# Reordering the beginning and the end of a decoder-layer kernel, with the sample tile's down products taken with stationary weights

### Which function is being tuned?

```
def block(x, pool_ctx, pos, run_mlstm, norm1, w_in, b_gate, w_pool, pool_scale, head_gain, w_out, norm2, w_up, w_down):
    u, q, k, v, o, ig, lf = mixer_inputs(x, norm1, w_in, b_gate)   # rmsnorm(x) @ w_in, 1024 -> 2568
    u_ext = concatenate([pool_ctx, u])                             # pooling needs 15 earlier rows
    pool_out = pool_mix(u_ext, pos, w_pool, pool_scale)
    h, mstate = run_mlstm(q, k, v, ig, lf)                         # chunked, state C, n, m
    x = x + mixer_output(pool_out, h, o, head_gain, w_out)
    x = x + square(relu(rmsnorm(x, norm2) @ w_up)) @ w_down        # 1024 -> 4096 -> 1024
    return x, u_ext[-15:], mstate
# for prompt and sample; then y = rmsnorm(x, norm_f), and the new states
```

### Which lines change?

In the beginning: ScalarE takes a small Exp ahead of its first wait; the sample's gates go ahead of tile 0's transposes; ScalarE's norm of tile 1 goes ahead of tile 0's softplus, and that of tile 2 ahead of the three `o` exponentials, with its transposes between two `o` products; the load of the pooling state (`spool`) is issued later, and GpSimd instead of ScalarE copies the new rows into it. In slot 13 (`S_SLOT`) the sample's output gating moves from the end of slot 12 into the slot, one fill group changes its place, and a tile's pooling product is earlier; the decays of tile 15 are later; a ring of store buffers has one more buffer (`ast5`). In the last stage the sample's down products have `w_down` as the stationary operand: 256 matmuls of 64 columns into PS[0], a copy, and 8 transposes behind the first half of the next tile. The last tile's norm and store are split in halves.

```diff
+
+N_S = DOWN.index(SAMP)
+D_SEQ = [(n, h) for n in range(17) for h in range(2)]
+D_SEQ.remove((N_S + 1, 0))
+D_SEQ.insert(2 * N_S, (N_S + 1, 0))
+ND = {k: n for n, k in enumerate(D_SEQ)}
...
+    elif _t == S_SLOT:
+        FILL[_t] = {'g': 2, 'u': 1, 'k': 1, 'mh': 0, 'out': 0, 'tr': 2, 'x2': 0}
...
             te.wait_ge(S('pset'), PSET['ident_bf'])
             xn_tr('xn', SAMP, 80)
-            xn_tr('xn', 0, 128)
             te.wait_ge(S('pset'), PSET['wgb'])
             gates(SAMP)
+            xn_tr('xn', 0, 128)
             fm('k', SAMP)
             gates(0)
             fm('k', 0)
...
             filled_m(ins, 'den', SAMP)
             tm('o', SAMP)
             tm('o', 0)
+            xn_tr('xn', 2, 128)
             tm('o', 1)
-            xn_tr('xn', 2, 128)
...
+            def sample_down(n):
+                av = a_view(n)
+                te.wait_ge(S('aT%d' % (n % 3)), 16 * (n // 3 + (n % 3 == 2)))
+                te.wait_ge(S('cs_drained'), 15)
+                for c in range(8):
+                    for f in range(32):
+                        ins = te.matmul(PS[0][:, c * 64:(c + 1) * 64], lhsT=wdn[f // 4][:, f % 4, c * 128:(c + 1) * 128],
+                                        rhs=av[:, f, :], start=f == 0, stop=f == 31)
+                ins.then_inc(S('sd_filled'), 1)
...
+            for n, half in D_SEQ:
+                if (n, half) == (N_S + 1, 0):
+                    sample_down(N_S)
                 t = DOWN[n]
                 rows_ = 64 if t == SAMP else 128
                 av = a_view(n)
...
+                d = ND[(n, half)]
+                b = PS[2 + d % 4]
+                if d >= 4:
+                    te.wait_ge(S('d_drained'), d - 3)
+                if t == SAMP:
+                    te.wait_ge(S('sd_copied'), 1)
+                    for c in range(4):
+                        ins = te.transpose(out=b[0:64, c * 128:(c + 1) * 128], in_=sdT[:, half * 4 + c, :], identity=ident_f[:])
+                    ins.then_inc(S('d_filled'), 1)
...
+            own(A(hj[0:1, 0, 0:1], ident_bf[0:1, 0:1], AF.Exp)._wait_ge(S('pset'), PSET['ident_bf']))
             se.wait_ge(S('xs_in'), 16)
             se.wait_ge(S('meta_in'), 16)
             norm(xt[3][0:80, :], st1, 80, 0)
             norm1(0)
             softplus(SAMP)
+            norm1(1)
             softplus(0)
-            norm1(1)
             softplus(1)
...
-            se.wait_ge(S('spool_in'), 16)
-            Us4 = Us[:].rearrange("p (g j) i -> p g j i", g=4)
-            for g in range(4):
-                ins = A(Us4[:, g, :, 15:19], uS[:, g, 0:64].rearrange("p (j t) -> p j t", t=4), AF.Copy)
-            ins.then_inc(S('us_ready'), 1)
+            A(uSs[:].rearrange("p (g t) -> p g t", g=4), uS[:, :, 0:64], AF.Copy).then_inc(S('us_copy'), 1)
...
             u_evict(1)
+            norm1(2)
             o_exp(SAMP)
             o_exp(0)
             o_exp(1)
             o_gate(0)
-            norm1(2)
...
+                if n == 16:
+                    break
+                se.wait_ge(S('d_drained'), ND[(n, 1)] + 1)
...
+            xl = xt[18 % 4]
+            se.wait_ge(S('d_drained'), ND[(16, 0)] + 1)
+            A(junk[:, 0:512], xl[:, 0:512], AF.Square, accum_out=s_[:, 0:1]).then_inc(S('sq0'), 1)
+            se.wait_ge(S('d_drained'), ND[(16, 1)] + 1)
+            own(A(junk[:, 512:1024], xl[:, 512:1024], AF.Square, accum_out=s_[:, 3:4]))
+            se.wait_ge(S('xg'), 2)
+            own(after_own(A(s_[:, 1:2], s_[:, 3:4], AF.Ln, scale=1.0 / D, bias=s_[:, 2:3])))
+            after_own(A(s_[:, 1:2], s_[:, 1:2], AF.Exp, scale=-0.5)).then_inc(S('frstd'), 1)
+            A(xl[:, 0:512], xl[:, 0:512], AF.Copy, scale=s_[:, 1:2])._wait_ge(S('frstd'), 17).then_inc(S('y0_ready'), 1)
+            se.wait_ge(S('y0_ready'), 1)
+            se.dma_start(out=yp[128 * DOWN[16]:128 * DOWN[16] + 128, 0:512], in_=xl[:, 0:512]).then_inc(S('y_last'), 16)
...
             xnt(SAMP)
+            gate_in(SAMP)
             xnt(0)
-            gate_in(SAMP)
             k_evict(SAMP)
             gate_in(0)
             k_evict(0)
             xnt(1)
             gate_in(1)
+            gate_samp()
             k_evict(1)
-            gate_samp()
...
+            xnt(2)
             ve.wait_ge(S('us_sums'), 1)
...
-            xnt(2)
...
+                if t == S_SLOT:
+                    ve.wait_ge(S('hrstd'), ssq_of(SAMP))
+                    samp(tt(W[:, 8:12], W[:, 8:12], W[:, 0:4], ALU.mult), 's3')
+                    ve.wait_ge(S('og_ready'), 3)
+                    ve.wait_ge(S('t1_filled'), N1[('mh', S_SLOT - 1)] + 1)
+                    ve.wait_ge(S('samp'), SD['s3'])
+                    for h in range(4):
+                        hc = slice(h * 128, (h + 1) * 128)
+                        samp(stt(mixh[0:64, hc], numX[:, h, :], W[:, 8 + h:9 + h], ogs[:, hc], ALU.mult, ALU.mult), 'mh%d' % h)
...
-                if t == S_SLOT - 1:
-                    ve.wait_ge(S('hrstd'), ssq_of(SAMP))
...
-            for n in range(17):
+            for n, half in D_SEQ:
...
+                if (n, half) == (N_S + 1, 0):
+                    ve.wait_ge(S('sd_filled'), 1)
+                    ve.tensor_copy(out=sdT[:].rearrange("p c t -> p (c t)"), in_=PS[0][:]).then_inc(S('sd_copied'), 1)
...
+                if (n, half) == (16, 0):
+                    s_ = stf[n % 2]
+                    ve.wait_ge(S('sq0'), 1)
+                    ve.tensor_scalar(out=s_[:, 2:3], in0=s_[:, 0:1], scalar1=1.0 / D, scalar2=EPS, op0=ALU.mult, op1=ALU.add).then_inc(S('xg'), 1)
+                    tt(xh, xh, gfB[:, 0:512], ALU.mult).then_inc(S('xg'), 1)
...
+                if n == 16:
+                    ve.wait_ge(S('frstd'), n + 1)
+                    stt(xh, xh, stf[n % 2][:, 1:2], gfB[:, 512:1024], ALU.mult, ALU.mult).then_inc(S('y_ready'), 1)
+                    break
...
+            ge.wait_ge(S('us_copy'), 1)
+            ge.wait_ge(S('spool_in'), 16)
+            ge.tensor_copy(out=Us[:, :, 15:19], in_=uSs[:].rearrange("p (a t) -> p a t", t=4)).then_inc(S('us_ready'), 1)
             ge.wait_ge(S('us_ready'), 1)
...
-            sy.wait_ge(S('w_in_v'), 16)
-            dma(Us[:].rearrange("p a b -> p (a b)"), spool, 'spool_in')
...
             sy.wait_ge(S('w_in_u'), 16)
+            x_load(2)
             dma(hgB[:], head_gain.partition_broadcast(128), 'hgB_in')
-            x_load(2)
+            dma(Us[:].rearrange("p a b -> p (a b)"), spool, 'spool_in')
...
+                    c0 = 512 if n == 16 else 0
+                    dma(yp[128 * t:128 * t + 128, c0:], xt[(n + 2) % 4][:, c0:], 'y_out%d' % (n % 4))
```

More of the change, by code:

```diff
@@ L38 @@
     A_SEQ += ([('g', _n), ('u', _n)] if _in else []) + [('pool', SAMP if _s else _t)] + ([('q', _n)] if _in else [])
-    A_SEQ += ([('out0', SAMP), ('out1', SAMP)] if _s else []) + ([('k', _n), ('v', _n)] if _in else [])
+    A_SEQ += ([('out0', SAMP), ('out1', SAMP), ('pool', _t)] if _s else []) + ([('k', _n), ('v', _n)] if _in else [])
     A_SEQ += [('c0', _t - 3)] if _t in C0_SLOTS else []
-    A_SEQ += ([('pool', _t)] if _s else []) + ([('o', _n)] if _in else []) + [('out0', _t), ('out1', _t)]
+    A_SEQ += ([('o', _n)] if _in else []) + [('out0', _t), ('out1', _t)]
     M_SEQ += [(_w, _t) for _w in ('qk', 'n01', 'n23', 'c01', 'c23')] + ([('nv', SAMP), ('nt', SAMP)] if _t == S_SLOT - 1 else [])
@@ L117 @@
 LATE_STORE = 46
-RING = [i % 2 for i in range(LATE_STORE)] + [2, 3, 4, 0, 1, 2, 4, 0, 1, 4, 0, 1, 4, 0]
+RING = [i % 2 for i in range(LATE_STORE)] + [2, 3, 4, 0, 1, 2, 4, 5, 0, 1, 4, 5, 0, 1]
 def uses(b, i):
@@ L253, in build_nc @@
         kTs = sb("kTs", [128, 4, 80], BF16, at=e5 + 4864)
-        rowsS = sb("rowsS", [4, 5, 128], at=off["xn2T1"]); den8 = sb("den8", [64, 8], at=e5 + 7104)
+        rowsS = sb("rowsS", [4, 5, 128], at=off["xn2T1"]); den8 = sb("den8", [64, 8], at=e5 + 7104); uSs = sb("uSs", [128, 256], at=e5 + 7136)
         pb = ((mix_base + 63) // 64) * 64
-        ast += [sb("ast%d" % (2 + i), [128, 2, 4, 128], BF16, at=off[w]) for i, w in enumerate(('xnT0', 'xnT1', 'C0b'))]
+        ast += [sb("ast%d" % (2 + i), [128, 2, 4, 128], BF16, at=off[w]) for i, w in enumerate(('xnT0', 'xnT1', 'C0b', 'og0'))]
         wdn = [sb("wdn%d" % u, [128, 4, D], BF16, at=(off['wk'], off['wv'], off['wq'], off['wu'], off['wo'], pb, off['w_out_sb'],
@@ L263, in build_nc @@
         gfB = sb("gfB", [128, D], at=off['wup0'] + 3 * 4096); junk = sb("junk", [128, D], BF16, at=off['wup2'])
+        sdT = sb("sdT", [128, 8, 64], at=off['wup3'])
         kz = [sb("kz%d" % i, [64, 4, 128], BF16, at=off['wup2'] + 2048 + 1024 * i) for i in range(2)]
@@ L612, in pe_program @@
                     out_proj(SAMP)
+                    pool_mm(t)
                 if n < NT:
@@ L620, in pe_program @@
                 fill(t, 'k')
-                if t == S_SLOT:
-                    pool_mm(t)
                 mixh_tr(t)
@@ L656, in pe_program @@
                 av = a_view(n)
[L657 to L661, removed]
```

(47 more changed lines are left out.)

### Where does the old version spend its time?

One profiled execution on the slowest core, in us unless ns is written; L12 is line 12 of the kernel. 1 busy time (PEld: TensorE's weight loads), 2 busy tenths in 40 slices (PEclk: granted clock), 3 DMA queues, 4 the chain that ended last, 5 costly groups with the idle time before them and its releaser, 6 DMA issues.

```text
span 832.6 us, 18907 instructions; the slowest of 8 cores (825.9 to 832.6 us)
## 1 busy us (share of the span) xinstructions
PE 762.9 (92%) x6607; PEld 528.8 (64%) x6659; DVE 402.3 (48%) x899; ACT 357.0 (43%) x884; POOL 174.3 (21%) x227
## 2 busy tenths in 40 slices
PE   2888779999999999999999888989999999999996
PEld 2666557786786786786787666778544444444442
DVE  1556754665665665665666645533213324231212
ACT  3356665656556656566657455433101010010101
POOL 4064442033023023033023042112101011000000
PEclk9798999999999999999999999989999999999999
DMA  9998899253343342341331249989434758353511
GB/s 166 180 177 136 145 166 169 71 115 70 74 115 67 76 116 68 76 115 54 77 103 53 53 104 138 183 138 189 153 127 144 238 200 251 142 188 129 153 74 51
DMA packets 65548, 104.97 MB, mean 126 GB/s; under 512 B 23200, under 2 KB 38496, under 8 KB 63664
## 3 DMA queue, kind: packets, MB, share of 16 engines
q1 hardware_dynamic: 51344, 77.32, 32.2%
q0 software_dynamic: 13824, 26.35, 22.7%
q10 hardware_dynamic: 288, 0.08, 0.1%
HBM read 93.38 MB, written 36.70 MB: 156 GB/s over the span
## 4 chain that ended last, share of the span: by engine, by line
PE 81%; DVE 5%; issue 5%; ACT 4%; DMA 3%; DVEq 0%; ACTq 0%; SPq 0%
PE B L669 28%; PE B L363 24%; PE B L336 9%; PE B L489 7%; PE B L347 6%; PE B L317 2%; DMA aTd<-ast 2%; ACT xn L683 1%; DMA xt<-xp 1%; PE B L370 1%; PE B L325 1%; ACT Dt L683 1%; ACT rr L683 1%; PE B L650 1%; PE B L403 0%
## 5 line engine op out<-in xcount | busy, mean ns | idle before, releaser
L363 PE MATMUL B<-xn2T,wup 128*128 128x256 bf16 x2048 | 240.8, 274 | 8.4 <-ACT rr L683 5.9
L669 PE MATMUL B<-wdn,aTl 128*128 128x512 bf16 (+1 forms) x1066 | 234.9, 379 | 1.4 <-issue 0.3
L363 PEld LDWEIGHTS B<-xn2T,wup 128*128 128x128 bf16 x2048 | 197.5, 98 | 38.6 <-issue 11.7
L669 PEld LDWEIGHTS B<-wdn,aTl 128*128 128x128 bf16 (+1 forms) x1088 | 106.5, 99 | 126.5 <-issue 0.4
L1002 DVE TENSOR_TENSOR ast<-rr 128x512 bf16<-128x512 f32 x116 | 96.6, 838 | 123.2 <-ACT rr L683 117.4
L1002 DVE TENSOR_TENSOR xt<-xt,B 128x512 f32<-128x512 f32 (+1 forms) x68 | 46.6, 686 | 187.7 <-PE B L669 149.7
L683 ACT ACTIVATE rr<-B 128x512 f32<-128x512 f32 x132 | 78.2, 595 | 126.5 <-PE B L363 117.7
L683 ACT ACTIVATE junk<-xt 128x1024 bf16<-128x1024 f32 (+1 forms) x17 | 18.0, 1057 | 214.5 <-DVE xt L1002 214.5
L489 PE MATMUL B<-w_out_sb,mixT 128*128 128x512 bf16 (+1 forms) x258 | 62.1, 386 | 6.7 <-issue 2.7
L1442 POOL TENSOR_SCALAR_AFFINE_SELECT Dt<-Dt 128x512 f32<-128x512 f32 x16 | 10.5, 655 | 227.7 <-ACT Dt L683 209.3
L489 PEld LDWEIGHTS B<-w_out_sb,mixT 128*128 128x128 bf16 (+1 forms) x272 | 26.0, 100 | 41.8 <-issue 14.7
(11 more groups left out here) (222 smaller groups left out, 927.8 us busy)
## 6 DMA issues: line engine op xcount, KB each, us to landing
aTd<-ast SPq DMA_DIRECT2D x56, 256.0 KB, 3.0
aTl<-aTd SPq DMA_DIRECT2D x14, 1024.0 KB, 6.9
xt<-xp SPq DMA_DIRECT2D x16, 512.0 KB, 5.7
wup<-w_up POOLq DMA_DIRECT2D x8, 1024.0 KB, 21.9
wdn<-w_down POOLq DMA_DIRECT2D x32, 256.0 KB, 9.7
yp<-xt SPq DMA_DIRECT2D x16, 512.0 KB, 6.0
x2d<-xt SPq DMA_DIRECT2D x14, 512.0 KB, 3.2
xt<-x2d SPq DMA_DIRECT2D x14, 512.0 KB, 8.2
```

The lines of the kernel that those rows point to most:

```text
L363: ins = te.matmul(b[:, hf * 256:(hf + 1) * 256], lhsT=wup[f // 4][:, k, (f % 4) * 128:(f % 4 + 1) * 128], rhs=xn2T[g % 2][:, k, :], start= ...
L669: ins = te.matmul(b[0:rows_, :], lhsT=av[:, f, 0:rows_], rhs=wdn[f // 4][:, f % 4, half * 512:(half + 1) * 512], start=f == 0, stop=f == 31)
```

### How long did it take before?

| what | before |
|---|---|
| median of 3 runs | 834.81 us (832.42 to 835.26) |
| the profiled execution, its own time | 833.72 us |
| its span, slowest core (core 4) | 832.6 us |
| spans of the 8 cores | 825.9 to 832.6 us |
| granted TensorE clock, by core | 0.979 to 0.988 |
| PE busy | 762.9 us (92%) |
| VectorE (DVE) busy | 402.3 us (48%) |
| ScalarE (ACT) busy | 357.0 us (43%) |
| GpSimd (POOL) busy | 174.3 us (21%) |

### What did the forecast say?

TensorE was taken to bound the kernel, busy 92% of the span with 81% of the chain of waits. The terms summed as 834.8 - 5.5 - 1.5 + 3 = 830.8 us, with 826 to 835 us 8 times in 10.

### Faster or slower?

The edit saved 0.6% of the run time.

The changed kernel takes 828.52 us (median of 11 runs) against 833.88 us for the kernel before (median of 11 runs). The ratio is 0.994, 95% interval 0.9924 to 0.9957: 0.006 x 833.88 = 5.0 us faster, between 3.6 and 6.3. The spans of the 8 cores went from 825.9 to 832.6 us down to 819.3 to 824.4 us.

The account below looks back on a forecast made before the run.

Parts of the forecast that it names:

- Slot 13 is worth little: Slot 13 of the loop: its edits were expected to gain little; no time was put on them in the sum.
- The beginning: Start of the kernel: TensorE's two idle times for ScalarE's norm, 7.1 us together, should shrink; gain taken as 5.5 us.
- both of ScalarE's norms: Before tile 1's and tile 2's transposes: norms issued earlier should remove TensorE waits of 2.3 and 4.8 us.
- VectorE's and GpSimd's chains: Loop's first slots hang on these chains, so some of the beginning's 7.1 us is lost, leaving 5.5.
- The sample's down products: Last stage: 256 products with stationary weights, transposes, new idleness and lower clock take about 17 us for 14: plus 3.
- The new wait for the bank PS[0]: Last stage: the sample's products wait for PS[0]'s 15th state product to be drained, 4.4 us of new TensorE idleness.
- 41 ns each: Sample's down products: time per product, from an 80-column product (1.31/32), giving 10.5 us for 256.
- 1 more for a lower clock: Sample's down products: a lower clock behind the new idleness may cost 1 us more.
- The end: Last tile: square (1.16 us) and scaling (1.28 us) by halves each cost about half, store half as large; gain 1.5 us.
- the halved store: End of the kernel: the last store is half as large, part of the 1.5 us gain.

### Why was the prediction right, and for which wrong reasons?

**The main cause of the 5.0 us is the reordering of slots 13 to 15 together with a sixth store buffer.** Those edits alone took the kernel before from 834.43 to 827.48 us, ratio 0.9919 (0.9892 to 0.9946). With the slots reordered and five buffers the ratio was 0.9995, with six buffers and the old order 0.9992: neither half shows a gain that can be told from noise, the two together give all.

The reordering shortens slots 12 to 15 by 5.4 us on the median core (92.0 to 86.6) and brings the eight cores, which took 91.0 to 97.2 us there, to 86.6 to 86.7. Waits of TensorE are the larger part of it (on core 4 they are 4.8 of 7.6 us), and the rest goes with the clock, which was 0.90 between 455 and 490 us on three of the eight cores before and is 1.00 on all after.

With five buffers the stretch behind grows by 6.2 us (194.56 to 200.71), because a square of VectorE waits for the landing of the store of what its buffer held, and that landing does not come sooner: on the eight cores the square ran at 535.0 to 542.9 us before, after 1.9 to 5.7 us of waiting, and at 535.8 to 543.6 with the slots reordered, after 6.3 to 11.8. With six buffers, 1.8 of the 5.4 us come back when the part stands alone and 1.2 in the whole change. What is left on the median core is less than the 6.8 us of the kernel's time, which is that of its slowest core. Which of the reordering's edits are needed beside the sixth buffer was not run.

The forecast of 830.8 us against 834.8 was a gain of 4.0 us, and 5.0 were measured. The total was near by luck: the terms were not, and their errors cancelled.

- "Slot 13 is worth little" is the step that failed: the term was put at nothing, and slots 12 to 15 gave 5.4 us on the median core. No row of that stage was read; TensorE's busy tenths of 8 between 458 and 562 us on the page before pointed to it. Before, TensorE stood there (on core 4) for 2.84 us behind VectorE's gating of the sample's heads, 1.99 us behind tile 13's pooling copy, and 2.45 us behind 2.2 us of decays that ScalarE took ahead of a relu. The new order took the first and the third away and put two waits, of 0.97 and 0.74 us, in the place of the second. The buffer ring, on which the gain turned out to depend, is not in the forecast at all.
- The beginning was taken for 5.5 us, and alone it measured a ratio of 0.9974 (0.9955 to 0.9993), 2.2 us. The mechanism was right up to the loop: both of ScalarE's norms were hidden, and TensorE came to tile 0's scores 8.7 us earlier (56.22 instead of 64.94, slowest core against slowest core). Then it waited 8.29 us, so that its next products came at 65.57 instead of 67.71, 2.1 us earlier (1.7 in the median of the eight cores). VectorE first had to make four pooling differences from GpSimd's sums. These sums ended only 2.8 us earlier (60.43 instead of 63.24), and the differences took 3.9 us instead of 1.6, because three of them now ran beside GpSimd's products, 1.29 us each instead of 0.21. The forecast had said that some of the gain would be lost in VectorE's and GpSimd's chains and allowed 1.6 of 7.1 us; it was about 5. That these two things set it is read from the traces of the whole change and of the beginning alone; no kernel was run with the differences made later, or with GpSimd's products behind them.
- A clock that falls behind a wait made the cores differ. In the 14 us from 66 to 80 us, behind the beginning's 8.29 us wait, the granted clock was 0.53 and 0.56, near the lower of its two levels (1.2 and 2.4 GHz), on cores 3 and 5, which after the change are the two slowest (823.3 and 824.4 us). On the six others it was 0.80 to 0.92, and before the change 0.74 to 0.87 on all eight, so the longer wait did not cost more clock on most cores. In the last stage it did on all: TensorE's new wait of 4.51 us was followed by a granted clock of 0.79 to 0.89 between 718 and 734 us on the eight cores, where it was 1.00 before. The Trainium skill ("TensorE: Matmul & The Clock Gate", "What's actually happening") says that the clock falls to 1.2 GHz after idleness; the trace agrees in the last stage.
- The sample's down products were taken for plus 3 us, and the last stage up to the last matmul grew by 1.0 (by 0.7 when it stood alone). The new wait for the bank PS[0] came as forecast, 4.51 us for 4.4. The products were over-sized at 41 ns each, from an 80-column product of the beginning: 10.5 us and 1 more for a lower clock were forecast, and on the eight cores the 256 products took 8.9 to 10.3 us with the low clock in them. The following two answers show them in the change, on core 2 and core 5 (us, PE busy and count, the other engines, granted clock, DMA share, GB/s):

```profile
726.00:730.00 4.00, 4.00 (x144) 4.00 (x141) 0.00 (x0) 0.00 (x0) 0.00 (x0) 1.00 0.02 4
```

```profile
726.00:730.00 4.00, 4.00 (x79) 4.00 (x77) 0.00 (x0) 0.00 (x0) 0.00 (x0) 0.50 0.97 372
```

  At a clock of 1.00 it is 4.00/144 = 28 ns each, at 0.50 it is 51 ns; these counts hold products cut by the window's edges, and by their starts in the trace the products follow each other every 29 and every 53 ns. How long the low clock behind the wait lasts differs by core: core 1 needed 8.9 us for the 256, core 5 needed 10.3. That is the spread of 97.7 to 99.2 us between the cores in this stretch.
- The end was taken for 1.5 us and gave 0.7: from the last matmul to the end of the span 6.06 us instead of 6.80. The last tile's square and scaling were split in halves, but a half cost more than half (the square 0.63 us instead of 1.06, the scaling 0.75 instead of 1.28), and the halved store bought nothing: from the scaling's end to the span's end it was 832.6 - 829.5 = 3.1 us before and 824.4 - 821.4 = 3.0 after.

The three parts (slots 13 to 15 with the buffer, the beginning, the last stage), each alone, add up to 6.8 + 2.2 + 0.8 = 9.8 us, and together they gave 5.0. The intervals are wide (2.3, 1.6 and 1.7 us to either side, 1.4 for the whole), but taken together they hardly cover the gap. The median core shows none: its span in the profiled executions is 827.1 us before, 4.4 less with the edits of slots 13 to 15 alone, 2.5 less with the beginning's, 1.8 more with the last stage's, which makes 5.1, and 5.7 less (821.4) with all. So the gap lies in the slowest cores; the two with the low clock behind the beginning's longer wait are the slowest of the one profiled execution, but whether that is the reason was not settled.

### What carries over to other kernels?

A wait that is taken away ahead of a buffer ring moves to the ring, if what empties it has a time of its own: look for the store that lands last, and give the ring one more buffer in the same change. Read every stage that a diff touches for its waits, above all those that look like housekeeping: a few us of one engine's work in front of another's are seen in the timeline, not in busy shares. Where a forecast hides a wait, ask what the freed engine waits for next, and which engines will then run side by side, and price that from the rows. Where the time is that of the slowest core, look at all cores: here a wait cost some of them a low clock as well, and others not.

### What did the runs show of the hardware?

VectorE's small pooling differences, 128 x 64 elements, took 0.21 us when GpSimd was idle and 1.29 to 1.30 us each while it ran products of 1.25 to 1.30 us on data in SBUF (three in a row at 60.68, 61.89 and 63.11 us). In these rows they do not slow down by a share; each ended about 0.1 us after the GpSimd product that had begun shortly before it. The Trainium skill ("SBUF — State Buffer", "Who interferes with whom") says that a VectorE instruction with two SBUF inputs contends with a GpSimd instruction that reads SBUF, under an exclusive lock; these rows agree, with 1.29 us beside 0.21.

A store of 256 KB of the squared products landed 3.0 us after its issue in the median of the kernel before, and 2.7 after the change. Between 480 and 560 us, where the weights of the last stage stream in, the median on core 6 was 9.4 us before and 15.2 after, with the two queues holding 86% and 97% of the DMA engines' time; on the eight cores it was 8.2 to 13.1 us before and 11.6 to 16.9 after. That the weights are the reason was not tested by a run of its own. The depth of this ring has to be judged by these numbers and not by the page's median.
